# Four buffers for the converted scan states, with conversions three blocks ahead

## The diff under test

`Sb` gets four buffers; two of them lie in the unused end of `H`. The conversion of block n waits for the product of block n-4, and the first use of the two buffers in `H` waits for the last product of `zproj`. Both engines convert three blocks before the loop; in the loop ScalarE converts block n+3 after the GELU of block n. The drains after the transposes (`ga_t`) come one half step later in the order of the two engines.

```diff
-        self.Sb = [Y[:, 19456 + i * 768:20224 + i * 768].rearrange(...) for i in range(2)]
-        self.Sb6 = [Y[:, 19456 + i * 768:20224 + i * 768].rearrange(...) for i in range(2)]
+        sbs = [Y[:, 19456:20224], Y[:, 20224:20992], H[:, 10752:11520], H[:, 11520:12288]]
+        self.Sb = [t.rearrange("p (r g c) -> p r g c", r=2, g=4) for t in sbs]
+        self.Sb6 = [t.rearrange("p (r g a c) -> p r g a c", r=2, g=4, a=6) for t in sbs]
...
     def sb_f(blk):                      # sb_b(blk) alike
-        if blk >= 2:
-            q.wait_ge("Y", blk - 2)
+        if blk >= 4:
+            q.wait_ge("Y", blk - 4)
+        elif blk >= 2:
+            q.wait_ge("zm", "za", 7, 2)
...
-            copy(K.Sb6[blk % 2][0:64, ri], xs, *(("SbF", blk) if ri else ()))
+            copy(K.Sb6[blk % 4][0:64, ri], xs, *(("SbF", blk) if ri else ()))
...
     # ScalarE; VectorE has the same order without gelu
-    for blk in range(17):
-        if blk < 16:
-            sb_f(blk)
-        if blk >= 1:
-            gelu(blk - 1)
-            if blk % 2 and blk >= 3:
-                ga_t((blk - 3) // 2)
+    for blk in range(3):
+        sb_f(blk)
+    for blk in range(16):
+        gelu(blk)
+        if blk + 3 < 16:
+            sb_f(blk + 3)
+        if blk % 2 == 0 and blk:
+            ga_t((blk - 2) // 2)
     ga_t(7)
```

More of the change, by code:

```diff
@@ L208, in __init__ @@
         self.Qv = [t[:, 1536:3584].rearrange("p (g r n) -> p g r n", g=4, r=2) for t in mq]
-        self.Sb = [Y[:, 19456 + i * 768:20224 + i * 768].rearrange("p (r g c) -> p r g c", r=2, g=4) for i in range(2)]
-        self.Sb6 = [Y[:, 19456 + i * 768:20224 + i * 768].rearrange("p (r g a c) -> p r g a c", r=2, g=4, a=6) for i in range(2)]
+        sbs = [Y[:, 19456:20224], Y[:, 20224:20992], H[:, 10752:11520], H[:, 11520:12288]]
+        self.Sb = [t.rearrange("p (r g c) -> p r g c", r=2, g=4) for t in sbs]
+        self.Sb6 = [t.rearrange("p (r g a c) -> p r g a c", r=2, g=4, a=6) for t in sbs]
         self.gaA = [Y[0:96, 20992 + i * 2048:23040 + i * 2048].rearrange("p (j n) -> p j n", n=128) for i in range(2)]
@@ L506, in s5_y @@
         q.wait_ge("SbB", blk)
-        Mv, Qv, Sb = K.Mv[mq_slot(blk)], K.Qv[mq_slot(blk)], K.Sb[blk % 2]
+        Mv, Qv, Sb = K.Mv[mq_slot(blk)], K.Qv[mq_slot(blk)], K.Sb[blk % 4]
         b = (4, 2)[blk % 2]
@@ L1467, in sb_b @@
     def sb_b(blk):
-        if blk >= 2:
-            q.wait_ge("Y", blk - 2)
+        if blk >= 4:
+            q.wait_ge("Y", blk - 4)
+        elif blk >= 2:
+            q.wait_ge("zm", "za", 7, 2)
         xs = K.Xs[64:128, :, :, 0:16, 4 * blk:4 * blk + 4].rearrange("q r l k g -> q r g l k")
         for ri in range(2):
-            e.tensor_copy(out=K.Sb6[blk % 2][64:128, ri, :, 0:2, ::-1], in_=xs[:, ri, :, 0:2]).then_inc(*q.up())
-            e.tensor_copy(out=K.Sb6[blk % 2][64:128, ri, :, 5:1:-1, ::-1], in_=xs[:, ri, :, 2:6]).then_inc(*q.up("SbB", blk))
+            e.tensor_copy(out=K.Sb6[blk % 4][64:128, ri, :, 0:2, ::-1], in_=xs[:, ri, :, 0:2]).then_inc(*q.up())
+            e.tensor_copy(out=K.Sb6[blk % 4][64:128, ri, :, 5:1:-1, ::-1], in_=xs[:, ri, :, 2:6]).then_inc(*q.up("SbB", blk))
     def ga_t(kt):
@@ L1749, in dve_program @@
     scan()
[L1750 to L1754, removed]
+    for blk in range(3):
+        sb_b(blk)
+    for blk in range(16):
+        if blk + 3 < 16:
+            sb_b(blk + 3)
+        if blk % 2 == 0 and blk:
+            ga_t((blk - 2) // 2)
     ga_t(7)
```

## What the kernel has to compute

```python
y = uf * d_skip                                   # uf: (B, L, 64 groups, 16)
for d in range(2):                                # forward, backward
    xr, xi = einsum('blgn,gpn->blgp', uf, bb)     # complex input
    hr, hi = associative_scan(..., reverse=(d == 1), axis=1)
    y = y + einsum('blgp,gpn->blgn', hr, c_re[d]) - einsum('blgp,gpn->blgn', hi, c_im[d])
g_a = gelu(y)
y_a = g_a * sigmoid(g_a @ w_glu + b_glu) * silu(z_a)
```

## The kernel as it stood

| | before |
|---|---|
| median of 3 runs | 1666.68 us (1665.48 to 1668.85) |
| profiled execution, its own time | 1670.71 us |
| its span on the slowest core (core 2) | 1669.0 us |
| spans of the eight cores | 1649.5 to 1669.0 us |
| busy: PE, DVE, ACT, POOL | 1326.5, 1108.7, 799.3, 87.0 us |
| mean granted TensorE clock of core 2 | 0.925 of full speed |
| chain that ended last | PE 47%, DVE 22%, ACT 11%, issue 10%, DMA 5%, SPq 4% |
| first to last product of the 16 blocks (L513) | 596.4 to 655.0 us |

### One profiled run, no edit

The page is one execution under the profiler, slowest core; times in us unless marked ns, Lnnn a source line. Parts: engine busy times, 40 slices in busy tenths (PEclk is TensorE's granted clock), DMA queues, the critical chain, the costliest instruction groups (busy, mean ns, idle before and its releaser), DMA issues.

```text
span 1669.0 us, 25751 instructions; the slowest of 8 cores (1649.5 to 1669.0 us)
## 1 busy us (share of the span) xinstructions
PE 1326.5 (79%) x8576; PEld 720.0 (43%) x8576; DVE 1108.7 (66%) x1877; ACT 799.3 (48%) x1429; POOL 87.0 (5%) x122
## 2 busy tenths in 40 slices
PE   0179999699699966866777777599499999999994
PEld 0055545343354455344555544344245544444441
DVE  5569886899258754778888888578512225555587
ACT  4524434323333376388888888546633332222211
POOL 0000000000120003000111110000000000000000
PEclk9979999787788998989999999799699999999997
DMA  7762536363998368670333332133800353242153
GB/s 168 186 102 70 120 108 125 133 184 123 213 263 192 109 183 224 146 130 22 67 68 68 68 66 55 54 106 136 172 1 1 90 138 85 94 125 76 63 164 114
DMA packets 91361, 192.36 MB, mean 115 GB/s; under 512 B 23376, under 2 KB 51928, under 8 KB 83552
## 3 DMA queue, kind: packets, MB, share of 16 engines
q1 hardware_dynamic: 68608, 138.92, 26.0%
q0 software_dynamic: 22624, 51.79, 19.5%
HBM read 180.22 MB, written 59.10 MB: 143 GB/s over the span
## 4 chain that ended last, share of the span: by engine, by line
PE 47%; DVE 22%; ACT 11%; issue 10%; DMA 5%; SPq 4%; DVEq 1%; POOL 0%; ACTq 0%; POOLq 0%
PE m_ps L546 5%; PE m_ps L704 5%; ACT m_X L1051 5%; PE m_ps L781 5%; PE m_ps L534 4%; PE m_ps L408 4%; DVE m_X L1368 4%; PE m_ps L794 3%; PE m_ps L801 3%; PE m_ps L593 2%; ACT m_Y L841 2%; SPq L1922 2%; DVE m_nmx L1511 2%; PE m_ps L741 2%; DVE m_stats L1227 2%
## 5 line engine op out<-in xcount | busy, mean ns | idle before, releaser
L841 ACT ACTIVATE m_Y<-m_ps 128x512 bf16<-128x512 f32 (+6 forms) x395 | 226.2, 603 | 202.3 <-PE m_ps L704 78.4
L1511 DVE TENSOR_REDUCE m_nmx<-m_ps 128x1 f32<-128x1280 f32 x128 | 189.9, 1485 | 20.0 <-PE m_ps L593 19.0
L1051 ACT ACTIVATE m_X<-m_ps,m_nmx 128x1280 bf16<-128x1280 f32 x128 | 169.9, 1327 | 26.4 <-DVE m_nmx L1511 21.4
L1368 DVE TENSOR_TENSOR m_X<-m_Y 128x1024 f32<-128x1024 f32 x128 | 151.0, 1221 | 17.3 <-DMA s_opQ<-m_X 10.7
L841 ACT ACTIVATE m_X<-m_ps 128x512 f32<-128x512 f32 (+6 forms) x178 | 78.9, 456 | 157.2 <-PE m_ps L534 52.5
L593 PE MATMUL m_ps<-m_X 128*128 128x512 bf16 (+1 forms) x384 | 92.7, 350 | 64.3 <-ACT m_X L1051 61.9
L408 PE MATMUL m_ps<-m_H,m_wr 128*128 128x512 bf16 x384 | 101.7, 421 | 1.6 <-ACT m_H L865 1.6
L534 PE MATMUL m_ps<-m_wr,m_H 128*128 128x512 bf16 x384 | 100.1, 421 | 0.0
L610 PE MATMUL m_ps<-m_identb,m_X 128*128 128x128 bf16 x704 | 97.3, 223 | 2.8 <-ACT m_X L841 1.3
L704 PE MATMUL m_ps<-m_H,m_wr 128*128 128x512 bf16 x384 | 88.5, 392 | 8.0 <-ACT m_H L865 6.3
L546 PE MATMUL m_ps<-m_H,m_wr 128*128 128x512 bf16 x384 | 89.1, 398 | 0.0
(11 more groups left out here) (247 smaller groups left out, 2563.7 us busy)
## 6 DMA issues: line engine op xcount, KB each, us to landing
m_X<-wfp SPq DMA_DIRECT2D x16, 1024.0 KB, 4.9
m_X<-xin SPq DMA_DIRECT2D x24, 512.0 KB, 4.6
m_wr<-wmod POOLq DMA_DIRECT2D x12, 1024.0 KB, 14.7
m_wr<-win_e POOLq DMA_DIRECT2D x12, 1024.0 KB, 15.6
s_opW<-m_Y SPq DMA_DIRECT2D x16, 512.0 KB, 3.2
s_opQ<-m_X SPq DMA_DIRECT2D x32, 256.0 KB, 4.1
m_Y<-s_opW SPq DMA_DIRECT2D x16, 512.0 KB, 8.4
m_wr<-win_o POOLq DMA_DIRECT2D x8, 1024.0 KB, 10.5
```

The lines of the kernel that those rows point to most:

```text
L841: e.activation(out=out, in_=in_, func=AF.Copy, scale=scale).then_inc(*q.up(*label))
L1051: e.activation(out=K.Pm[i % 2][m], in_=K.bank(3 * m, 3)[:, 0:1280], func=AF.Exp, bias=K.nmx[:, c:c + 1], scale=1.0, accum_out=K.Z[:, h % 2 ...
L1368: e.tensor_tensor(out=t.rearrange("q (g k m) -> q g k m", k=16, m=16), in0=tab[:, gs, :].unsqueeze(3).to_broadcast([128, 4, 16, 16]), in1= ...
L1511: e.reduce_max(out=K.nmx[:, c:c + 1], in_=K.bank(3 * m, 3)[:, 0:1280], axis=AX.X, negate=True).then_inc(*q.up("nm", i, m))
```

## Expected

Operator loads were taken to bound the blocks, and the DMA backlog the gated linear unit. Room of 2.1 and about 1.4 us was to end backlog and stage 2 to 4 us earlier: 1666.7 minus 3.2 gives 1663.5 us, range 1659.5 to 1667.5.

## Measured

Change in run time: +0.41%.

The kernel became slower: the median is 1674.17 us against 1667.54 us (20 runs each), a ratio of 1.0041 with a 95% interval of 1.0027 to 1.0054, so about 6.8 us. The ratio leaves out two of the 20 executions of the kernel after, 1727.62 and 1751.51 us, in which four cores ran at a lower granted clock.

The account below looks back on a forecast made before the run.

Parts of the forecast that it names:

- That the blocks are held back by their operator loads, so that earlier conversions bring little: In the 16 blocks: operator loads, not conversions, set the pace; the last product ends at most about 0.3 us earlier.
- the prediction allowed 0.3 us: At the end of the 16 blocks: the last product ends at most about 0.3 us earlier.
- The reading under it: From block 8 on: TensorE mostly starts a block when its `s_opQ` tile lands; block 13 begins at 645.64 us so.
- That both streams start about 4 us sooner: Behind the blocks: block 15's conversion is done near 646.2 us, so SyncE's loads and GpSimd's clear start about 4 us earlier.
- That the DMA backlog then ends 2 to 4 us sooner: In the gated linear unit: DMA engines, full there (share 1.12), take work earlier, so their backlog ends 2 to 4 us earlier.
- So the backlog ends 2 to 4 us earlier, and the stage with it: Gated linear unit: the stage ends with the DMA backlog, 2 to 4 us earlier; 3.2 us taken off the time.
- the last wait of VectorE in the gated linear unit: VectorE's last stall there, until 688.17 us, ends with a `zs` tile that sits behind the DMA backlog.
- its own terms, 2.1 and 1.4 us: Room in the DMA engines for earlier work: 2.1 us in the 9 us before 650, about 1.4 us in the dip behind.
- That the last product ends no later: End of the 16 blocks: loads take back the removed stalls; the last product ends at most about 0.3 us earlier.
- the strongest way to the other side: Earlier loads crowd the last operator loads: products 14 and 15 start 2 us later, 1668.5 us; slower by over 0.2%: chance 0.14.

## Looking back

### Why the prediction was wrong

The prediction was 1663.5 us, faster by 3.2 us; measured was a ratio of 1.0041, slower by about 6.8 us.

**The main cause.** The four buffers let the last conversion of states finish sooner, and that lets two streams of loads go sooner that wait for it: SyncE's for the gated linear unit and the attention heads, and GpSimd's for masks, caches and three `wmod` tiles of 1 MB. The first then runs beside the last operator tile, for which block 15 waits; the second runs beside the loads of head 1, behind which the third `zs` tile stands, for which VectorE waits. With the four buffers kept and both streams held to about their old time, the kernel took 0.9996 of before (interval 0.9982 to 1.0010); with both early it took 1.0041 (1.0027 to 1.0054). The stretches below are means over eight cores of one profiled execution each. "Last product" is the start of the first product of block 15's last group, and the end of the unit is the start of VectorE's last multiply in the gated linear unit.

**That the blocks are held back by their operator loads, so that earlier conversions bring little: right for the time, too strong for the blocks.** With the streams held, the last product came 1.6 us sooner behind the first than before (55.69 against 57.25 us), where the prediction allowed 0.3 us, and the unit ended 2.2 us sooner (109.2 against 111.4 us). In time the gain was none that can be measured. The reading under it, that from block 8 on TensorE mostly starts a block when its `s_opQ` tile lands, holds for four of those eight blocks on the core that it was read from (blocks 8, 9, 10 and 13).

**That both streams start about 4 us sooner: right.** GpSimd's clear started on average 2.0 us behind the last operator load (643.4 against 641.4 us) where it had started 5.7 us behind it (641.6 against 635.8), so 3.7 us sooner.

**That the DMA backlog then ends 2 to 4 us sooner: right.** Counted from the last product it ended at 35.5 us on average before and at 32.4 us after; counted from block 0 it ended 2.2 us sooner. On the cores read the DMA share is down to 0.14 at 32 to 36 us behind the last product (682.6 to 686.6 us, last product 650.6), where the core of before still has 0.77 at 32 to 36 us (687 to 691, last product 655.0).

**"So the backlog ends 2 to 4 us earlier, and the stage with it": this step failed.** The prediction let the last wait of VectorE in the gated linear unit end with the backlog, and took 3.2 us off the time for it (its own terms, 2.1 and 1.4 us, add up to 3.5). What VectorE waits for is one tile, and that landed later: the third `zs` tile is issued 14 to 16 us behind the last product and stands in SyncE's queue behind the loads of head 1. `wmod` goes through GpSimd's queue. On the cores read the loads of head 1 were issued at 657.8 us and `wmod` at 663.8 before, so the head's loads had 6 us ahead of it; after, at 653.8 and 653.9. On the mean of eight cores the lead was 5.9 us before, and after it `wmod` came 0.2 us ahead of them. They then share the DMA engines with `wmod` from the start, and the `zs` tile behind them lands later although everything together is done sooner: 16.6 us from issue to landing on the mean of eight cores, against 11.7 us before (18.1 against 11.5 us on the cores read). With `wmod` alone issued sooner in the kernel before, the same wait grew to 14.8 us on the core read, the tile took 19.3 us to land on the mean of eight cores, and the kernel took 1.0028 of before (1.0015 to 1.0041). The Trainium skill, "DMA: Bandwidth & Descriptors", section "Queues, rings and completion order", says that a DMA engine takes turns between the queues that have work for it, packet by packet. By that rule early `wmod` packets slow the queue in which the critical tile stands; the landing times agree. With `wmod` alone put back in the changed kernel the tile took 13.2 us to land, but the kernel still took 1.0033 of before, which can't be told from 1.0041: the other failure, which follows, was still there.

**That the last product ends no later: this failed too.** The prediction named earlier loads that crowd the last operator loads as the strongest way to the other side (products 14 and 15 2 us later, 1668.5 us). It came true for block 15 alone; block 14 began 4.6 us behind the issue of the last operator tile, where before it began 5.3 us behind it. On average block 15 began 10.1 us behind the issue of its last operator tile, against 9.1 us before and 7.8 us with the four buffers and both streams held. It then ran slower: its 16 products spread over 2.8 us in place of 1.65 us, as on six of the cores, where TensorE had waited 2.1 to 4.0 us for the tile, they ran mostly at its lower clock (on the core read granted 0.54 from 648.1 to 651.7 us). A seventh core had waited 2.68 us and ran them at the full clock. The prediction had no term for this. The last product was 12.3 us behind the issue of the tile, against 10.4 us before. With SyncE's stream alone early the last product was late (12.0 us behind its load) and the kernel took 1.0042 of before; with SyncE's stream held and GpSimd's early it was not (9.4 us), and the kernel took 1.0023 (0.9999 to 1.0047). A late last product also delays the loads of head 1, which wait for the last transpose, towards `wmod`: with SyncE's stream alone early the lead of these loads shrank to 2.6 us on average (0.3 us on one core), and the unit ended 56.3 us behind the last product, against 53.5 us with both streams held. That this half of the loss so brings on the other is read from one execution and was not tested by itself.

**The sum.** Between the held and the changed kernel, the start of block 15 accounts for 2.3 us, its slower products for 0.9 us up to the last group and the unit for 3.2 us, less 0.7 us by which the last operator load was issued sooner, counted from block 0: 5.7 us, which is the whole stretch (114.9 against 109.2), against about 7.5 us between the two ratios. Against the kernel before itself the stretch shows 3.5 of the 6.8 us, from one profiled execution of each. The remainder was not found in a stretch; the time is that of the slowest of eight cores, and one profiled execution cannot settle a difference of 2 to 3 us.

### What to carry to other kernels

When a change lets an engine finish its part sooner, list what waits for that part, above all queues of loads, and ask for each which transfer on the critical chain it will now run beside or ahead of. An earlier end of the whole DMA backlog is worth nothing if the one tile that an engine waits for stands behind shared queues; follow that tile by its queue, what is ahead of it there, and what other queues hold at that time. A release that is late by accident can be what keeps bulk prefetches away from critical loads; if a buffer change removes it, put an explicit wait in its place and measure with and without. Here the two waits took the time from 1.0041 to 0.9996 of before: they undid the loss and brought no gain.

### What the runs showed of the hardware

- Loads issued later on SyncE's own queue held up one issued earlier. With SyncE's stream early and GpSimd's late, block 15 waited until 10.2 us on average behind the issue of its last tile; with both late, 7.8 us. Whether this is in the DMA engines, in the memory or in the making of descriptors was not tried, nor which of SyncE's loads do it.
- After a wait of 2.49 us for that tile, TensorE did 16 products of 256 columns in 3.2 us (start of the first to start of the last), where at the full clock they take 1.65 us. The granted clock of the stretch was 0.54, so it ran mostly at 1.2 GHz. The length of the wait did not decide it alone: after 2.68 us on another core of the same execution the products took 1.65 us. The Trainium skill, "TensorE: Matmul & The Clock Gate", section "What's actually happening", names 1.2 and 2.4 GHz as the two levels; the factor of two here agrees.
- SyncE's stream early alone cost 0.42% (interval 0.28 to 0.57%), GpSimd's alone 0.23% (-0.01 to 0.47%), and both together 0.41% (0.27 to 0.54%). The medians do not add up, but the intervals are too wide to say that the losses do not.
